# Query products spread over the waits of an RWKV-7 core, its transposes on three PSUM banks, and gate products moved in the attention

## The edit

It moves products in TensorE's program order and changes the banks of the token transposes; the number of products stays. The transposes go round banks 7, 1 and 6 instead of 7, 0, 1 and 6, so the first Query unit's bank 0 waits only for the projection that used it. Query products are placed: 2 before the sixth transpose, 4 instead of 5 before the value transposes; 2 before the second tile's small products; 1 more before the first transposes of M in each tile; 3 instead of 5 in each half of the first tile's level one; 2 at levels two and four of the second tile; 2 in each `apply_inverse`; 5, 8 and 6 instead of 3, 6 and 4 between the last chunks. 31 instead of 46 are left for the end. In the attention all 72 gate products of the start go ahead of the second scores, 6 are put before the fourth transpose of a later pair, and 5 fewer are held back until the scores' banks are read.

```diff
--- before.py
+++ after.py
@@ -565,8 +565,10 @@
                     c, k = divmod(i, KD)
                     if i == 0:
                         landed(n, n % RING)
-                        if u < 2:
-                            pe.wait_ge(S("tok_read"), 6 + u)
+                        if u == 0:
+                            pe.wait_ge(S("proj_read"), 7)
+                        elif u == 1:
+                            pe.wait_ge(S("tok_read"), 8)
                         elif u < 4:
                             pe.wait_ge(S("M_ready"), 1 + u)
                             pe.wait_ge(S("X_ready"), 1 + u)
@@ -581,19 +583,20 @@
 
             for i, (src, ready) in enumerate(((bT, "b_ready"), (kaT, "ka_ready"), (alT, "al_ready"), (vT, "z_ready"))):
                 if i == 3:
-                    pe.wait_ge(S("tok_read"), 6)
-                    q_columns(5)
+                    q_columns(4)
                 pe.wait_ge(S(ready), 7 if i == 3 else 1)
                 for t in range(NT):
                     j = NT * i + t
                     if j == 1:
                         pe.wait_ge(S("proj_read"), 7)
-                    if j == 3:
+                    if j == 2:
                         pe.wait_ge(S("kknorm"), 1)
-                    if j >= 4:
-                        pe.wait_ge(S("tok_read"), j - 3)
+                    if j >= 3:
+                        if j == 5:
+                            q_columns(2)
+                        pe.wait_ge(S("tok_read"), j - 2)
                     for c in range(NPAIR):
-                        m = tr(ps[:, (7, 0, 1, 6)[j % 4], c * P:(c + 1) * P], src[:, c, t * P:(t + 1) * P])
+                        m = tr(ps[:, (7, 1, 6)[j % 3], c * P:(c + 1) * P], src[:, c, t * P:(t + 1) * P])
                     m.then_inc(S("tok_out"), 1)
 
             pe.wait_ge(S("rho_ready"), 1)
@@ -618,8 +622,7 @@
                                 m.then_inc(S("mats_out"), 1)
                     if n >= 2:
                         g = n - 2
-                        if n == 3:
-                            q_columns(6)
+                        q_columns(6 if n == 3 else 1)
                         pe.wait_ge(S("mats_read"), 8 * t + 4 * g + 4)
                         pe.wait_ge(S("tok_read"), 8)
                         for h in range(4):
@@ -630,7 +633,9 @@
 
                 for g in range(2):
                     if l == 1:
-                        q_columns(5)
+                        q_columns(5 if t else 3)
+                    if t and l in (2, 4) and g == 0:
+                        q_columns(2)
                     pe.wait_ge(S("mlev_ready"), (LEVELS - 1) * 2 * t + 2 * (l - 1) + g + 1)
                     pe.wait_ge(S("Z_ready"), LEVELS * 2 * t + 2 * (l - 1) + g + 1)
                     if l == 1:
@@ -734,8 +740,8 @@
 
             apply_inverse(1)
             turn_outputs(0)
-            for step, count in ((lambda: chunk_inputs(1, 0), 3), (lambda: chunk_state(1, 0), 6),
-                                (lambda: chunk_inputs(1, 1), 4), (lambda: tile_outputs(1), 0)):
+            for step, count in ((lambda: chunk_inputs(1, 0), 5), (lambda: chunk_state(1, 0), 8),
+                                (lambda: chunk_inputs(1, 1), 6), (lambda: tile_outputs(1), 0)):
                 step()
                 q_columns(count)
             q_columns(2 * KD * (K_UNIT - Q_UNIT) - q_mms[0])
@@ -806,11 +812,10 @@
 
             scores(0)
             gate_columns(GATE_MMS)
+            gate_columns(GATE_MMS + GATE_MMS // 2)
             for n in range(NPAIR):
                 if n + 1 < NPAIR:
                     scores(n + 1)
-                if n == 0:
-                    gate_columns(GATE_MMS + GATE_MMS // 2)
                 for g in range(NG_ATT):
                     i = n * NG_ATT + g
                     pe.wait_ge(S("probs_ready"), 4 * n + 3)
@@ -820,10 +825,12 @@
                     tr(ps[:, 5, 0:P], s0[:, g * P:(g + 1) * P])
                     tr(ps[:, 5, P:2 * P], s0[:, 384 + g * T:384 + g * T + P])
                     tr(ps[:, 5, 2 * P:3 * P], s0[:, 384 + g * T + P:384 + (g + 1) * T])
+                    if g == 0 and n:
+                        gate_columns(gates_due(i) - 18)
                     pe.wait_ge(S("probs_ready"), 4 * n + 4)
                     tr(ps[:, 5, 3 * P:4 * P], s1[:, 384 + g * T + P:384 + (g + 1) * T]).then_inc(S("PT_out"), 1)
                     if g == 0 and n + 1 < NPAIR:
-                        gate_columns(gates_due(i) - 12)
+                        gate_columns(gates_due(i) - 7)
                         pe.wait_ge(S("scores_read"), 12 * (n + 1) + 6)
                     tr(ps[:, 4, 2 * P:3 * P], s1[:, g * P:(g + 1) * P])
                     tr(ps[:, 4, 3 * P:4 * P], s1[:, 384 + g * T:384 + g * T + P]).then_inc(S("PT_out"), 1)
@@ -1075,7 +1082,7 @@
                 for t in range(NT):
                     j = NT * i + t
                     a.wait_ge(S("tok_out"), j + 1)
-                    copy(dst[:, t], ps[:, (7, 0, 1, 6)[j % 4]]).then_inc(S("tok_read"), 1)
+                    copy(dst[:, t], ps[:, (7, 1, 6)[j % 3]]).then_inc(S("tok_read"), 1)
 
             def take_M(t):
                 for g in range(2):
```

## The computation

```python
h = rmsnorm(x, norm_mix[i])
proj = h @ w_in[i]
z_rwkv = token_shift(proj[..., :RWKV_COLS], rwkv_mu[i])
qkv = proj[..., RWKV_COLS:RWKV_COLS + ATTN_COLS]
gates = jax.nn.sigmoid(proj[..., RWKV_COLS + ATTN_COLS:].astype(jnp.float32))
y_a = rwkv7_time_mix(z_rwkv, ...)
y_b = dilated_mixture_attention(qkv, slopes)
merged = gates[:, :, 0] * (y_a @ w_proj_a[i]) + gates[:, :, 1] * (y_b @ w_proj_b[i])
x = x + merged @ w_out[i]
x = x + hierarchical_moe(rmsnorm(x, norm_moe[i]), ...)
ple_gate = jax.nn.sigmoid(rmsnorm(x, norm_ple[i]) @ w_ple_gate[i])
x = x + ple_gate * (p[i] @ w_ple_proj[i])
# inside rwkv7_time_mix, for every token:
sa = jnp.einsum('bhij,bhj->bhi', state, -kk_t)
state = (state * w_t[:, :, None, :]
         + sa[..., :, None] * (kk_t * a_t)[:, :, None, :]
         + v_t[..., :, None] * k_t[:, :, None, :])
y = jnp.einsum('bhij,bhj->bhi', state, r_t)
```

## The kernel as it stood

| | before |
|---|---|
| median of 3 runs | 673.23 us (672.49 to 673.27) |
| profiled execution, its own time | 669.44 us |
| its span | 667.7 us |
| granted TensorE clock, mean | 0.972 |
| busy: TensorE, VectorE, ScalarE, GpSimd | 91%, 40%, 34%, 15% |
| chain of waits, share of TensorE | 59% |
| chain of waits, share of the DMA queue | 17% |

### One profiled run, no edit

How to read it: one execution, slowest core, us unless ns; L and a number is a source line. 1 busy time by engine, 2 the same in 40 slices (tenths; PEclk the granted TensorE clock), 3 DMA queues, 4 the chain that set the end, 5 groups by cost and what they waited for, 6 DMA issues and landing times.

```text
span 667.7 us, 9825 instructions
## 1 busy us (share of the span) xinstructions
PE 605.1 (91%) x4074; PEld 455.0 (68%) x4074; DVE 265.7 (40%) x434; ACT 224.7 (34%) x340; POOL 99.2 (15%) x81
## 2 busy tenths in 40 slices
PE   6999999899899999989999999799999987777895
PEld 5887789788788999988878887544433332322474
DVE  4269852733531643367552474511111111011273
ACT  2532324132203444445546743411211111100484
POOL 1000051240203200014446820000000000000000
PEclk9999999999989999999999999899999996988999
DMA  8533110010013857516251899999999999999901
GB/s 320 207 126 127 64 64 1 7 57 2 0 64 127 315 189 288 189 64 208 109 190 64 347 401 382 383 376 425 421 422 422 420 422 423 422 421 422 414 13 64
DMA packets 23076, 156.57 MB, mean 235 GB/s; under 512 B 2688, under 2 KB 2816, under 8 KB 4608
## 3 DMA queue, kind: packets, MB, share of 16 engines
q1 hardware_dynamic: 23040, 156.06, 59.5%
HBM read 155.00 MB, written 1.05 MB: 234 GB/s over the span
## 4 chain that ended last, share of the span: by engine, by line
PE 59%; SPq 17%; DVE 9%; DMA 5%; ACT 3%; issue 3%; POOL 3%; DVEq 0%; PEldq 0%; ACTq 0%
SPq L402 11%; PE ps L511 7%; PE ps L576 6%; SPq L410 5%; PE ps L758 5%; PE ps L767 5%; PE ps L801 5%; DMA mem_high<-wd 4%; PE ps L493 3%; PE ps L1015 3%; PE ps L639 3%; PE ps L886 3%; PE ps L945 2%; PE ps L655 2%; POOL late_part L1358 2%
## 5 line engine op out<-in xcount | busy, mean ns | idle before, releaser
L1028 ACT ACTIVATE mem_low<-ps 128x512 f32<-128x512 f32 (+1 forms) x94 | 52.3, 587 | 152.2 <-PE ps L493 39.3
L1358 POOL TENSOR_TENSOR part<-mem_low,part 128x512 fp32r<-128x512 f32 x40 | 55.8, 1396 | 144.3 <-ACT part L1028 141.9
L945 PE MATMUL ps<-mem_low,mem_high 128*32 128x512 f32 x512 | 64.8, 633 | 12.5 <-DMA mem_low<-wgu 12.4
L1028 ACT ACTIVATE mem_high<-ps 128x512 f32<-128x512 f32 (+2 forms) x41 | 21.0, 513 | 87.1 <-PE ps L970 31.2
L801 PE MATMUL ps<-part 128*128 128x256 f32 x384 | 50.1, 286 | 0.0
L801 PEld LDWEIGHTS ps<-part 128*128 128x128 f32 x384 | 47.1, 191 | 0.2
L576 PE MATMUL ps<-mem_high,mem_low 128*128 128x256 f32 x192 | 45.7, 392 | 1.0 <-ACT mem_low L1028 1.0
L1028 ACT ACTIVATE part<-mem_low 128x2048 fp32r<-128x2048 f32 x22 | 41.9, 1905 | 12.7 <-DMA mem_low<-stream 8.3
L936 PEld LDWEIGHTS ps<-mem_high 128*128 128x128 f32 x256 | 32.3, 198 | 19.8 <-issue 19.8
L945 PEld LDWEIGHTS ps<-mem_low,mem_high 128*32 128x32 f32 x512 | 14.3, 112 | 41.9 <-issue 27.7
L1351 POOL TENSOR_TENSOR mem_low<-mem_low,mem_high 128x512 f32<-128x512 f32 x20 | 24.0, 1212 | 123.2 <-ACT mem_low L1028 109.3
(11 more groups left out here) (256 smaller groups left out, 906.7 us busy)
## 6 DMA issues: line engine op xcount, KB each, us to landing
mem_low<-wgu SPq DMA_DIRECT2D x64, 1024.0 KB, 25.6
mem_low<-stream SPq DMA_DIRECT2D x41, 1024.0 KB, 4.9
mem_high<-wd SPq DMA_DIRECT2D x16, 1024.0 KB, 26.0
mem_low<-wd SPq DMA_DIRECT2D x16, 1024.0 KB, 23.3
mem_low<-wpg SPq DMA_DIRECT2D x4, 1024.0 KB, 26.0
mem_high<-crw SPq DMA_DIRECT2D x1, 1280.0 KB, 14.7
mem_low<-xT SPq DMA_DIRECT2D x4, 256.0 KB, 4.1
mem_low<-xtok SPq DMA_DIRECT2D x1, 1024.0 KB, 5.4
```

What stands on the lines that cost most here:

```text
L945: m = mm(ps[e * SLOTS:(e + 1) * SLOTS, 6], hg[:, k, e * SLOTS:(e + 1) * SLOTS], gu_w[q][j][e // 2][:, e % 2, k % 2], start=k == 0, stop=k ...
L1028: return A(o, i, ACT.Copy, scale=scale)
L1358: ins = Pg.tensor_tensor(low[:, cs], whole[:, cs], high[:, cs].bitcast(F32), ALU.subtract)
```

## Forecast, written ahead of the run

The prediction took TensorE to bound the kernel where the change acts. Net 3.1 us in the core, 1.1 us of clock and 1.9 us of attention, less 0.4 us in the merge, gave 5.7 us: 667.5 us, range 665.0 to 670.8.

## Timing with the edit

New time over old: 0.9869, so faster.

The changed kernel takes 662.18 us (median of 6, 660.25 to 663.48), the one before 672.33 us beside it (median of 6). The ratio is 0.9869, 95% interval 0.9844 to 0.9894: 8.8 us faster (7.1 to 10.5). The two medians by themselves lie 10.2 us apart, which that interval holds.

A forecast was written before the change was run, and what follows sets the result against it.

The forecast's parts named there:

- The waits that are filled in the core: Core: Query products moved from the last burst fill TensorE's waits before transposes, solved system, small products, copies, L696; 5.2 us gained.
- The four products put at levels two and four of the second tile: Second tile's levels two and four in the core: these products meet no wait and are neutral.
- The new bank wait: Ahead of the second tile's level one: third Query unit waits for its bank until the row at 131.79 ends; 1.2 us lost.
- A wait for GpSimd in the first tile's level one: First tile: three products instead of five no longer cover the wait for GpSimd; 0.9 us lost.
- The clock: Half clock at 184 us after the long wait cost 1.9 us; disappearance given six chances in ten, 1.1 us gained.
- The attention: Attention: 17 gate products instead of 12 before a wait, 0.6 us in each of three head pairs; 1.9 us with the last.
- The last pair: Attention's last head pair: its gain is included in the attention's 1.9 us, beside 0.6 us in each of three pairs.
- The burst moved ahead of the second scores: Attention, ahead of the second scores: the burst of gate products only exchanges places, no gain forecast.
- The loss of 0.4 us late in the merge: Late in the merge: 0.4 us taken off the gain for GpSimd.
- The experts' stream passes the gain on: Experts: their stream starts when buffers come free, so the gain made earlier is let pass.

The follow-up runs named there:

- The core part alone: Transposes and Query products as in the change, attention's gate products as before, against the kernel before: 665.03 us, ratio 0.9925.
- the attention part alone: The attention's three gate-product edits put into the kernel before, core as before, against the kernel before: 668.56 us, ratio 0.9973.

## Afterwards

### Why the prediction had the direction right and the size too small

The prediction said 667.5 us with a range down to 665.0; the time was 662.2 us. It forecast 5.7 us, and the kernel is 8.8 us faster (7.1 to 10.5) in one comparison and 8.0 us (6.0 to 9.9) in another. **The main cause of the gain is the one it named: products moved out of a stretch where TensorE is the bound into TensorE's own waits, 3.5 us in the core and 2.3 us in the attention, and a TensorE clock that no longer falls to half between the last chunks, 1.7 us.** With 0.4 us of the core that no term accounts for, the two stages are 7.9 us shorter in the traces. The core part alone made the kernel 5.0 us faster (3.2 to 6.9), the attention part alone 1.8 us (0.3 to 3.4). Three terms of the forecast failed: a wait for GpSimd that doesn't exist, a new wait for a PSUM bank that was priced too low, and the clock's recovery, which was discounted to a chance.

Point by point:

- **The waits that are filled in the core, forecast 5.2 us: right.** TensorE's named waits there were 9.7 us in sum before and 6.2 us after, of which 1.7 us are a new one: 5.2 us filled. The four products put at levels two and four of the second tile filled none, as forecast: the levels' waits are 1.6 us before and after.
- **The new bank wait, forecast 1.2 us: mis-sized.** The third Query unit now begins two products after the second tile's last transposes, and its bank counts as free only when VectorE has signalled; TensorE stood 1.72 us there, ahead of the product at 131.08 us. The row of VectorE in the trace of before that gives this signal ended at 131.79 + 0.74 = 132.53 us. Three products behind it, 0.43 us each, end at 133.8 us, where the five of before ended at 132.3 us, so by the same rows some 1.6 us could have been estimated. VectorE had read the bank 0.8 us earlier: its read in the changed kernel ended at 129.47 + 0.69 = 130.16 us, and the signal came with the next instruction, which doesn't touch the bank and ended at 130.94 us:

```profile
129.47 0.69 DVE L1483 TENSOR_TENSOR mem_low<-ps,mem_high 128x512 f32<-128x512 f32 x1
...
130.20 0.74 DVE L1484 TENSOR_TENSOR mem_low<-mem_low,mem_high 128x512 f32<-128x512 f32 x1
```

- **A wait for GpSimd in the first tile's level one, forecast 0.9 us: it doesn't exist.** With three products instead of five ahead of it, the level's first product started at 87.59 us, straight behind them, while the GpSimd row that the prediction took for its source only began at 87.16 us:

```profile
86.29 1.47 PE L578 MATMUL ps<-mem_high,mem_low 128*128 128x256 f32 x6
...
87.59 1.05 PE L644 MATMUL ps<-mem_low 128*128 128x128 f32 x8
```

```profile
87.16 6.29 POOL L1358 TENSOR_TENSOR mem_low<-mem_low,mem_high 128x512 f32<-128x512 f32 x5 [3.88 <-ACT mem_low L1035]
```

  GpSimd makes one such product for each half of the heads. The one for the first half, which is the one that counts here, had already run, at 82.03 us; the row at 87.16 us begins with the second half's, whose products on TensorE start at 89.78 us, also without a wait:

```profile
82.03 1.25 POOL L1358 TENSOR_TENSOR mem_low<-mem_low,mem_high 128x512 f32<-128x512 f32 x1 [78.72 <-ACT mem_low L1035]
```

  In the sum this miss and the one before it partly cancel: 1.2 + 0.9 = 2.1 us were charged for the two waits, and 1.7 us were paid.

- **The clock, priced at 1.1 us as six chances in ten of 1.9 us: it recovered in full, and that is worth 1.7 us.** In all three traces with the 1.57 or 1.58 us wait between the last chunks (before, the attention part alone, and the whole change with the chunks' products put back to 3, 6 and 4) the clock fell to 0.50, the 1.2 GHz level, 0.8 to 2.0 us behind the wait's end. In all five with 5, 8 and 6 products and a wait of 0.71 us it stayed at 1.00, also in the kernel before with nothing changed but these counts. So the counts decide over this fall. Its cost can be read from the windows of the kernel before as the share of the clock that is missing in each:

```profile
182.00:184.00 2.00, 2.00 (x15) 0.88 0.00 0
184.00:186.00 2.00, 2.00 (x6) 0.50 0.00 0
186.00:188.00 2.00, 2.00 (x8) 0.76 0.03 8
```

  That is 2 x 0.12 + 2 x 0.50 + 2 x 0.24 = 1.7 us, a little under the 1.9 us of the prediction, and the same for the attention part alone. In the third of the traces the fall cost 3.3 us. That the wait's length is the reason, as the prediction supposed, stays open: the new wait of 1.7 us before the third Query unit is longer, and the clock held behind it in five traces of five. The Trainium skill, "TensorE: Matmul & The Clock Gate", section "A second HAM failure mode: psum-queue depth-cycling", tells of a kernel in which TensorE "micro-idles" between groups of products, cycling through PSUM banks, often enough for the clock to swing between its two levels. These traces agree in so far as the clock fell behind waits as short as 0.85 and 1.57 us.
- **The attention, forecast 1.9 us: right, a little low.** Attention and merge take 99.0 to 99.1 us instead of 101.3 us, 2.3 us less, in each of the five traces that have the edit. Of the 0.6 us forecast for each of three head pairs the first gave 0.4 us, the second and third 0.6 us each. The last pair gave 0.5 us where 0.1 us was left for it; its wait of 0.24 us before the fourth transpose is gone. The burst moved ahead of the second scores exchanged a wait of 1.01 us before the scores for one of 0.78 us before the burst, 0.2 us gained where nothing was forecast.
- **The loss of 0.4 us late in the merge: absent.** The wait for GpSimd there is 0.40 us before and 0.41 us after. The experts' stream passes the gain on, as forecast: from the experts' first transposes to the end it takes 220.0 to 220.5 us in all eight traces.
- **The time it was counted from.** The forecast is the median of 673.2 us less 5.7 us, while its terms were read from one execution of 669.44 us. Beside the runs of the change and of the experiments the kernel before had medians of 670.6 to 672.3 us, so a usual execution is 1 to 3 us slower than the traced one and may hold losses that this trace doesn't show. Part of that may be a second fall of the clock, between the two tiles: the kernel before with only the chunks' counts changed lost 3.7 us there in its trace, and four of its ten executions took 670.8 to 673.0 us against 667.0 to 669.0 us of the others. What sets it off is open. The 0.85 and 0.78 us waits between the tiles alone didn't: with them put back into the changed kernel, six executions stood within 1.3 us and the core was longer by just these 1.6 us, and in the traces of the kernel before and of the attention part alone the clock held behind the same two waits. How often this fall occurs in the kernel before wasn't measured, as only one execution of it was traced.

In sum, the traces show 5.2 - 1.7 = 3.5 us of named waits in the core, 1.7 us of clock, 2.3 us of attention and 0.4 us in the core without a name, 7.9 us. The forecast was 5.2 - 1.2 - 0.9 + 1.1 + 1.9 - 0.4 = 5.7 us. With every term at its measured size it would have been 673.2 - 7.9 = 665.3 us, just inside the range. The other 3.1 us to the measured 662.2 us belong to no term. 0.9 us are there because the kernel before took 672.3 us and not 673.2 us beside the change. The rest is the 2.9 us by which such a usual execution is slower than the traced one, less some 0.8 us by which the traced execution of the change came later to its first transpose, ahead of every edit. Why usual executions of before are slower stays open.

### What to carry to other kernels

A product moved from a saturated burst into another engine's wait is worth its own duration, and here the gains of separate waits added up (5.2 us forecast and 5.2 us found). Check for every moved unit which bank or buffer it now needs earlier, and with which instruction that is signalled free: one moved too far ahead cost 1.7 us here. Before a wait is charged to an engine, count which of its rows gives the signal, as a helper's line holds several. Where a trace shows the clock fall behind one wait, filling that wait may give the clock back as well, here each time in five traces; but a wait of the same length elsewhere need not have such a price. And compare the one traced execution with the median of many before its losses are taken for all that there are.

### What the runs showed of the hardware

TensorE's granted clock fell to 0.50 behind a wait of 1.57 to 1.58 us between the last chunks in three traces of three, and held there with 0.71 us in five of five. It held too behind a wait of 1.7 us before a Query product, in five of five, so the length of a single wait doesn't tell whether the clock falls. While it was low TensorE worked without a gap; the fall cost 1.7 us in two of the traces and 3.3 us in the third. After a wait of 0.85 us between the two tiles it fell in one trace (3.7 us lost, with a further wait of 0.78 us inside the fall) and held in three others with the same two waits: those of the kernel before, of the attention part alone and of the changed kernel with the two waits put back. The times of ten executions of that first kernel lay in two groups some 4 us apart, which such falls would explain; only one of the ten was traced.
